# Masking causal attention by VectorE's minimum on the probabilities instead of by matmuls, with values four steps later

## The diff under test

The mask matmul on the diagonal goes, with its two constant blocks. In its place VectorE takes, once the exponential is there, the minimum of the half visible block of PT with a block of 0 (hidden) and 3e38 (visible); the values matmul of such a step waits for that. The values matmul of step n is issued four steps later than before in TensorE's order, and the reading of sums and the divisions of finished heads move by the same four steps. Only the values move: the logits keep their place two steps ahead, and the quotas of other matmuls are the same.

```diff
+LAG = 4
...
-                diag = j >= 4 * g
-                mm = e.matmul(out[:, off:TT], lhsT=kT[:, j // 4, h // 2, j % 4 * 128:(j % 4 + 1) * 128],
-                              rhs=q[:, h // 2, off:TT], start=True, stop=not diag)
-                if diag:
-                    mm = e.matmul(out[:, off:off + 128], lhsT=ident_bf[:], rhs=mneg_bf[:], start=False, stop=True)
-                mm.then_inc(full, 1)
+                e.matmul(out[:, off:TT], lhsT=kT[:, j // 4, h // 2, j % 4 * 128:(j % 4 + 1) * 128],
+                         rhs=q[:, h // 2, off:TT], start=True, stop=True).then_inc(full, 1)
...
-                e.wait_ge(*banks.released(("s", l, n)))
+                if j >= 4 * g:
+                    e.wait_ge(masked_ready.sem, masked_ready[l, n])
+                else:
+                    e.wait_ge(*banks.released(("s", l, n)))
...
-                for n in range(len(STEPS)):
+                for n in range(len(STEPS) + LAG):
                     if n + 2 < len(STEPS):
                         logits(l, n + 2)
-                    for _ in range(QUOTA[n]):
+                    for _ in range(QUOTA[n] if n < len(STEPS) else 0):
                         next(fill)
-                    mix_values(l, n)
+                    if n >= LAG:
+                        mix_values(l, n - LAG)
...
-                heads = {n + 2: i for i, n in HEAD_END.items()}
+                heads = {n + 2 + LAG: i for i, n in HEAD_END.items()}
...
+            def mask(l, n):
+
+                g, h, j = STEPS[n]
+                if j < 4 * g:
+                    return
+                off = j * 128 - g * TT
+                block = PT[:, n % 8, off:off + 128]
+                if (l, n) == (0, 0):
+                    e.wait_ge(keep_in.sem, keep_in[0])
+                e.wait_ge(*banks.released(("s", l, n)))
+                e.tensor_tensor(out=block, in0=block, in1=keep_bf[:], op=ALU.min).then_inc(
+                    masked_ready.sem, masked_ready.mark((l, n)))
...
-                heads = {n + (3 if i < 16 else 1): i for i, n in HEAD_END.items()}
-                for n in range(len(STEPS) + 4):
+                heads = {n + LAG + (3 if i < 16 else 1): i for i, n in HEAD_END.items()}
+                for n in range(len(STEPS) + LAG + 4):
+                    if 1 <= n <= len(STEPS):
+                        mask(l, n - 1)
```

More of the change, by code:

```diff
@@ L23 @@
 NCON = 162
-NCON_D = 418
-CON_ID, CON_MNEG = 162, 290
-MASK_NEG = -30000.0
+NCON_D = 290
+CON_KEEP = 162
+KEEP_MAX = 3.0e38
 CON_MASK, CON_INVW, CON_INVC = 0, 128, 130
@@ L311, in build_nc @@
         cons_sb = sb("cons_sb", [128, NCON], F32)
-        ident_bf = sb("ident_bf", [128, 128], BF16)
-        mneg_bf = sb("mneg_bf", [128, 128], BF16)
+        keep_bf = sb("keep_bf", [128, 128], BF16)
         ones_bf = sb("ones_bf", [128, 128], BF16)
@@ L428, in build_nc @@
         vec_in = [Sig(sem("vec%d_in" % l)) for l in range(DEPTH)]
-        ident_in = Sig(sem("ident_in"))
-        mneg_in = Sig(sem("mneg_in"))
+        keep_in = Sig(sem("keep_in"))
         wpool_in = [Sig(sem("wpool%d_in" % i)) for i in range(8)]
@@ L466, in build_nc @@
         vones_ready = Sig(sem("vones_ready"))
+        masked_ready = Sig(sem("masked_ready"))
         qzero_ready = Sig(sem("qzero_ready"))
@@ L473, in build_nc @@
         sigs = x_in + [s for pair in x_start for s in pair] + x_out + vec_in + wpool_in + ring_in + mod_in + last_start_in + [
-            cons_in, c_in, ident_in, mneg_in, wf_in, sc_ready, sqy_ready, sqx_ready, sqf_ready, sum_ready, rstd_ready, h_ready,
+            cons_in, c_in, keep_in, wf_in, sc_ready, sqy_ready, sqx_ready, sqf_ready, sum_ready, rstd_ready, h_ready,
             softplus_ready, sums_ready, att_ready, relu_ready, const_ready, mod_ready, column_ready, xr_ready, h0_ready, yr_ready, x_ready, bias_ready,
-            div_ready, conv_ready, mean_ready, term_ready, merged_ready, a_ready, vones_ready, qzero_ready, qhalf_ready, half_ready, wzero_ready,
+            div_ready, conv_ready, mean_ready, term_ready, merged_ready, a_ready, vones_ready, masked_ready, qzero_ready, qhalf_ready, half_ready, wzero_ready,
             win_ready, sqy_read]
@@ L683, in logits @@
                         e.wait_ge(*banks.released(("q", l, g, c)))
-                if (l, n) == (0, 0):
-                    e.wait_ge(ident_in.sem, ident_in[0])
-                    e.wait_ge(mneg_in.sem, mneg_in[0])
                 if n == 0:
@@ L1697, in gpsimd_program @@
             first_x(e, 3)
[L1698 to L1701, removed]
+            e.dma_start(out=keep_bf[:], in_=cons_d[:, CON_KEEP:CON_KEEP + 128]).then_inc(
+                keep_in.sem, keep_in.mark(0, 16))
             e.wait_ge(wzero_ready.sem, wzero_ready[0])
@@ L1795, in _consts @@
     cons[:, CON_MASK:CON_MASK + 128] = (s[None, :] >= s[:, None]).astype(np.float32)
-    cons[:, CON_ID:CON_ID + 128] = np.eye(128, dtype=np.float32)
-    cons[:, CON_MNEG:CON_MNEG + 128] = np.where(s[None, :] < s[:, None], MASK_NEG, 0.0).astype(np.float32)
+    cons[:, CON_KEEP:CON_KEEP + 128] = np.where(s[None, :] < s[:, None], 0.0, KEEP_MAX).astype(np.float32)
     wins = (2, 4, 8, 16)
```

## The program it belongs to

```python
def forgetting_attention(q, k, v, f_logit):
    log_f = jax.nn.log_sigmoid(f_logit.astype(jnp.float32))
    cum_f = jnp.cumsum(log_f, axis=1).transpose(0, 2, 1)
    scale = dh ** -0.5
    for i in range(s // Q_BLOCK):
        ...
        logits = jnp.einsum('bhqd,bhkd->bhqk', qb, kb).astype(jnp.float32) * scale
        logits = logits + cum_f[:, :, qs:qe, None] - cum_f[:, :, None, :qe]
        causal = jnp.arange(qs, qe)[:, None] >= jnp.arange(qe)[None, :]
        logits = jnp.where(causal[None, None], logits, NEG_INF)
        p = jax.nn.softmax(logits, axis=-1).astype(v.dtype)
        outs.append(jnp.einsum('bhqk,bhkd->bhqd', p, vb))
```

## The kernel as it stood

| what | value |
|---|---|
| median of three runs | 2125.7 us |
| profiled execution, slowest core | 2129.0 us span |
| TensorE busy | 2041.8 us (96%) |
| VectorE busy | 1152.1 us (54%) |
| ScalarE busy | 1048.5 us (49%) |
| exponentials (L999) | 366.1 us busy, 640 instructions |
| reciprocals of one head's sums (L1358) | 107.3 us busy, 32 instructions of 3352 ns |

### One profiled run, no edit

How to read it: one execution, slowest core, us unless ns; L and a number is a source line. 1 busy time by engine, 2 the same in 40 slices (tenths; PEclk the granted TensorE clock), 3 DMA queues, 4 the chain that set the end, 5 groups by cost and what they waited for, 6 DMA issues and landing times.

```text
span 2129.0 us, 31268 instructions; the slowest of 8 cores (2118.9 to 2129.0 us)
## 1 busy us (share of the span) xinstructions
PE 2041.8 (96%) x10112; PEld 947.7 (45%) x10112; DVE 1152.1 (54%) x1655; ACT 1048.5 (49%) x1791; POOL 164.5 (8%) x216
## 2 busy tenths in 40 slices
PE   3989998999999999999999999999999999999995
PEld 1444443444444444444444444444444444444442
DVE  1567765877578400751057676666757751155214
ACT  2879994222486411552138799822237752133211
POOL 5000121000000000000020012200000000000000
PEclk9999999999999999999999999999999999999998
DMA  9403004555355444474430211244533554457442
GB/s 180 123 9 52 8 14 70 99 108 110 99 137 141 80 80 78 103 196 80 79 80 41 41 21 21 42 88 69 99 111 100 119 119 79 75 106 195 80 79 79
DMA packets 27946, 185.88 MB, mean 87 GB/s; under 512 B 4240, under 2 KB 4368, under 8 KB 9232
## 3 DMA queue, kind: packets, MB, share of 16 engines
q0 software_dynamic: 19504, 130.20, 34.0%
q1 hardware_dynamic: 8288, 53.69, 7.0%
HBM read 282.60 MB, written 25.17 MB: 145 GB/s over the span
## 4 chain that ended last, share of the span: by engine, by line
PE 88%; DVE 4%; DMA 3%; issue 2%; ACT 2%; POOL 0%; DVEq 0%; ACTq 0%; SPq 0%; POOLq 0%
PE ps L773 21%; PE ps L784 20%; PE ps L732 14%; PE ps L709 5%; PE ps L643 5%; PE ps L694 5%; PE ps L747 5%; PE ps L762 4%; PE ps L633 3%; PE ps L609 2%; DMA ring<-w_tiles 2%; DVE xr L1346 1%; PE ps L554 1%; DMA X<-c 1%; DVE X L1255 1%
## 5 line engine op out<-in xcount | busy, mean ns | idle before, releaser
L773 PE MATMUL ps<-H,ring 128*128 128x512 bf16 x2048 | 446.6, 379 | 0.0
L784 PE MATMUL ps<-M,ring 128*128 128x512 bf16 x2048 | 444.0, 379 | 0.0
L999 ACT ACTIVATE X<-ps,bias_sb 128x512 bf16<-128x512 f32 (+3 forms) x640 | 366.1, 627 | 37.0 <-PE ps L694 15.9
L732 PE MATMUL ps<-H,ring 128*128 128x512 bf16 x1536 | 365.4, 381 | 5.9 <-ACT Y L1086 5.9
L784 PEld LDWEIGHTS ps<-M,ring 128*128 128x128 bf16 x2048 | 200.3, 98 | 241.7
L773 PEld LDWEIGHTS ps<-H,ring 128*128 128x128 bf16 x2048 | 200.3, 98 | 241.7
L1086 ACT ACTIVATE Y<-ps 128x512 f32<-128x512 f32 x192 | 113.9, 597 | 297.6 <-PE ps L732 297.5
L954 ACT ACTIVATE Y<-ps 128x512 f32<-128x512 f32 x100 | 59.2, 592 | 361.0 <-PE ps L784 361.0
L732 PEld LDWEIGHTS ps<-H,ring 128*128 128x128 bf16 x1536 | 150.5, 98 | 189.0 <-issue 10.1
L709 PE MATMUL ps<-X,M 128*128 128x512 bf16 (+3 forms) x640 | 222.3, 347 | 9.2 <-ACT X L999 8.7
L1466 DVE TENSOR_TENSOR Y<-ps,Y 128x512 f32<-128x512 f32 x192 | 131.7, 689 | 105.4 <-ACT Y L1086 104.7
(11 more groups left out here) (152 smaller groups left out, 2211.9 us busy)
## 6 DMA issues: line engine op xcount, KB each, us to landing
ring<-w_tiles POOLq DMA_DIRECT2D x94, 1024.0 KB, 8.4
X<-w_ada POOLq DMA_DIRECT2D x20, 1024.0 KB, 8.4
xmix<-M SPq DMA_DIRECT2D x4, 2048.0 KB, 10.4
xff<-X SPq DMA_DIRECT2D x4, 2048.0 KB, 7.3
X<-xmix SPq DMA_DIRECT2D x4, 2048.0 KB, 12.7
Y<-xT POOLq DMA_DIRECT2D x4, 1024.0 KB, 31.0
X<-xT SPq DMA_DIRECT2D x2, 2048.0 KB, 11.0
M<-xT SPq DMA_DIRECT2D x2, 2048.0 KB, 8.2
```

The lines of the kernel that those rows point to most:

```text
L732: mm = e.matmul(out[:], lhsT=k8(s)[:, k, b * 128:(b + 1) * 128], rhs=H[:, t, k, :], start=k == 0, stop=k == KD - 1)
L773: mm = e.matmul(out[:], lhsT=k8(s)[:, k, cc * 128:(cc + 1) * 128], rhs=H[:, hf * 2 + tl, k, :], start=k == 0, stop=k == KD - 1)
L784: mm = e.matmul(out[:], lhsT=k32(s)[:, kc, :], rhs=aT(kc, tl), start=kc == 0, stop=kc == 31)
L999: e.activation(out=PT[:, n % 8, off:TT], in_=ps[n % 3][:, off:TT], func=AF.Exp, bias=bias_sb[:, g, h, j:j + 1], scale=0.125).then_inc(bank ...
```

## Timing with the edit

Change in run time: +1.9%.

| | before | after |
|---|---|---|
| median | 2125.55 us | 2166.9 us |
| ratio | | 1.0191, 95% interval 1.0179 to 1.0204 |
| profiled span, slowest core | 2129.0 us | 2166.3 us |
| attention, layer 0 and layer 1 | 236.9, 236.6 us | 260.1, 260.4 us |

The change costs 41 us, 1.9% with an interval of 1.8 to 2.0%, and the forecast range ended at 2140.

A forecast was written before the change was run, and what follows sets the result against it. TensorE was taken to bound the kernel, sharing that role in attention, where ScalarE's exponentials soon limit gains. From 2125.7 us, less 9 for mask matmuls, less 6 for later values, plus 9 for minimums: about 2120 us, range 2100 to 2140.

The forecast's parts named there:

- The mask matmuls cost 14 us at most: Attention on TensorE: dropping 256 mask matmuls saves 14 us at most; 9 us credited, as ScalarE has little to give.
- Values four steps later gain 6 us: Values matmuls in attention: four more steps hide the exponentials' latency, 7.2 us of visible idle; 6 us credited.
- A minimum takes about 0.25 us: VectorE in attention: 256 added minimums of about 0.25 us, 64 us in all, harmless in throughput on a half-busy engine.
- Minimums behind divisions: Query tiles 0 and 1: masks behind divides use up the four steps and delay evictions; 9 us charged.
- The strongest way to the other side: Attention: 48 reciprocals each stall TensorE about 1.2 us, 58 us less 15 gained, about 2169 us; slower by over 2%: 4%.
- a flat charge: Attention, query tiles 0 and 1: about 4.5 us per layer, 9 us in all, for late masks and delayed evictions.

## Afterwards

### Why the prediction was wrong

The kernel after took 2166.9 us where 2125.6 us was the time before, and 2120 us with a range of 2100 to 2140 was forecast. The main cause: with the mask on VectorE, TensorE's values matmul waits for a minimum of 242 ns that stands in VectorE's fixed order behind a division, whose reciprocal takes 3.35 us, in some places with window and convolution work on top. The profile after shows 32 such waits of 49.9 us together, up to 4.24 us each. With the minimums kept in place but the values not waiting for them, the two attention stretches were 55.5 us shorter (232.5 us per layer instead of 260.1 and 260.4). With the reciprocals replaced by multiplications of 0.4 to 0.7 us the waits fell to 5.5 us, and the changed kernel took 2104.1 us where the old one with the same replacement took 2114.3 us. The Trainium skill, PSUM — Partial Sum Buffer, section "Engine vs sequencer instructions", calls VectorE's queue strictly first in, first out. By that rule a minimum has its turn only behind all that was queued ahead of it. The trace agrees: four minimums came out together at 218.44 us, as the convolution's last operation (0.75 us from 217.77) ended.

Point by point:

- *The mask matmuls cost 14 us at most, 9 of it to be had, since ScalarE's exponentials limit the rest.* The bound was read rightly from starts 0.05 us apart. With the values later and nobody waiting for the minimums, attention was 2.5 us shorter than with the values later and the matmuls kept (465.0 for 467.5 us over both layers): TensorE was busy for 9.8 us less and idle for 7.3 us more. Of these 7.3 us, 6.1 are waits for evictions by VectorE and 0.7 waits for exponentials. So 9 us was too much for this kernel with its divisions as they are, and what took it back was VectorE's longer queue, not ScalarE. With short divisions the later values and the mask together gained 10.2 us.
- *Values four steps later gain 6 us, as a wait for exponentials goes.* Right in mechanism and size: with that alone the kernel took 2120.3 us for 2126.4 in the same set of runs, and attention was 3 us shorter per layer. The wait before the values vanished and 2.9 us of it showed before the logits.
- *A minimum takes about 0.25 us and VectorE's throughput is harmless.* Right: 242 ns, 52.5 us in all, VectorE at 55%.
- *Minimums behind divisions, and the evictions that they delay cost 9 us.* This is the step that failed, by a factor of six: what came back when nobody waited for the minimums was 55.5 us. It had three parts.
  - In query tiles 0 and 1 the slack was counted as four steps of about 1 us. But there the division stands right before the third diagonal block's minimum, and VectorE reaches it late: in tile 1, with steps of about 0.75 us, one began at 189.39 us, when TensorE was one step short of needing that minimum. Division and multiplication (3.35 and 0.69 us) then held TensorE for 3.20 us. These two tiles have about half of the waits.
  - Tiles 2 and 3 were held safe and not charged. They carry the other half, 24.5 us of it on first diagonal blocks. A division alone fits there: in the longest wait the division began at 208.95 us and TensorE needed the minimum at 214.57 us (218.81 less the wait of 4.24), 5.6 us later, and reciprocal and multiplication take 4.1 us. But window means and convolution stand right behind the division, or right before it, without a pause, and made a run of 9.5 us (208.95 to 218.44). With the short division that run was 6.8 us, and the wait 1.58 us.
  - A wait costs more than its length. Of the 55.5 us, 39.6 were idle time of TensorE, and 15.9 were longer busy time for the same matmuls: those in flight overlap by 0.16 us (a duration of 0.38 less 0.22 between starts), which is lost at each restart, and the granted clock is lower behind long waits (below).
- *The strongest way to the other side: 48 stalls of 1.2 us, about 2169 us.* This is nearly what came, 2166.9 us, with 32 waits of 1.56 us in place of 48 of 1.2. The mechanism was seen, and "slower by over 2%" was given 4%. That the time still lies within 2% of before, where 93% had been put, is luck: the ratio of 1.0191 has an interval up to 1.0204, and the size of the step that failed was missed all the same. The sum behind the 2169 us was lucky too, as the waits are fewer and longer than it had them. The rows for the mechanism were at hand: what stands in VectorE's order ahead of each minimum can be laid against the steps of TensorE, from the code and a few durations. It was done roughly for tiles 0 and 1, with steps of 1 us, and not at all for tiles 2 and 3; a flat charge stood in for it.

### What to carry to other kernels

Before you put a short operation on a half-idle engine and make the bottleneck wait for it, ask what stands ahead of it in that engine's order, not how busy the engine is. Lay the longest run of instructions there (here 4.1 us, or 9.5 us with the convolution) against the slack in time. The cautious measure of the slack is the lag times the shortest step (here four steps of about 0.65 us, 2.6 us). If the run doesn't fit, look in the order of both engines for when it can start at the earliest and when the short result is needed (here 5.6 us apart in query tile 2). If that is too little as well, shorten or split the long operation or move it behind the short one first. Here the same change gained 10 us once the reciprocals were replaced by short multiplications, which leaves attention out of the result; a short division that is also right was not tried.

### What the runs showed of the hardware beyond that

The matmuls behind the waits ran slower as well. Windows of the kernel after around the wait that ended at 165.03 us (the third number from the end is the granted clock), and TensorE's timeline behind it:

```profile
160.00:165.00 5.00, 2.41 (x11) 0.79 (x10) 4.79 (x5) 3.13 (x6) 0.00 (x0) 0.95 0.89 136
165.00:170.00 5.00, 4.97 (x20) 2.36 (x21) 1.88 (x6) 3.10 (x6) 0.00 (x0) 0.70 0.49 77
```

```profile
165.03 0.37 PE L705 MATMUL ps<-X,M 128*128 128x256 bf16 x1 [2.62 <-DVE X L1400]
...
166.69 0.63 PE L633 MATMUL ps<-H,ring 128*128 128x512 bf16 x1
167.11 0.63 PE L705 MATMUL ps<-X,M 128*128 128x512 bf16 x1
```

After 2.6 us of waiting the granted clock was 0.70 on average over the next 5 us, a mean over its two levels of 1.2 and 2.4 GHz, and 512-column matmuls started 0.42 us apart instead of 0.22. After the wait of 4.24 us it was the same (two starts at 220.05 and 220.48 us). The Trainium skill, TensorE: Matmul & The Clock Gate, section "Wait — 56ns, not 53.3ns?", gives 426.7 ns for such a start-to-start at the low level and 215.7 ns at the high one, and the trace agrees with both.

What it adds up to is in the windows of the two attention stretches (length, then TensorE busy as the first of the engines; the granted clock is again the third number from the end), first of the kernel after, then of the one in which the minimums are kept but nobody waits for them:

```profile
99.10:359.20 260.10, 230.30 (x1169) 108.11 (x1167) 190.69 (x313) 213.10 (x382) 30.69 (x37) 0.97 0.12 19
1148.00:1408.40 260.40, 232.34 (x1167) 108.94 (x1167) 190.03 (x311) 212.24 (x380) 34.00 (x38) 0.96 0.10 19
```

```profile
99.10:331.60 232.50, 222.83 (x1168) 106.72 (x1167) 187.77 (x307) 211.00 (x382) 30.04 (x37) 0.99 0.11 19
1122.10:1354.60 232.50, 223.91 (x1167) 107.13 (x1168) 186.96 (x305) 209.84 (x380) 33.55 (x38) 0.99 0.11 19
```

The same matmuls keep TensorE busy for 462.6 us with the waits and for 446.7 without them. That is why the page after shows TensorE as busy as before in spite of 256 matmuls fewer. Of these 15.9 us at most 5 are lost overlap (an estimate: 32 waits of 0.16 us); the other 11 or so fit the lower clock, though no run held the clock and changed the waits alone.

A reciprocal of 512 columns took 3.35 us, on 64 partitions out of PSUM as on 128 out of SBUF, and a multiplication of the same shapes 685 and 425 ns: five to eight times less. The old kernel gains from shorter divisions as well, 2114.3 us for 2126.4: TensorE's waits for evictions by VectorE, 5.5 us in its input projection, are gone, and those of the values for exponentials fall from 8.7 to 5.3 us.
